# A hybrid encoder block on eight cores: VectorE's program of the first stage in another order, and GpSimd's pooling sums in six parts

**Trace summary.** How to read it: one execution, slowest core, us unless ns; L and a number is a source line. 1 busy time by engine, 2 the same in 40 slices (tenths; PEclk the granted TensorE clock), 3 DMA queues, 4 the chain that set the end, 5 groups by cost and what they waited for, 6 DMA issues and landing times.

```text
span 480.5 us, 7494 instructions; the slowest of 8 cores (476.0 to 480.5 us)
## 1 busy us (share of the span) xinstructions
PE 427.6 (89%) x2930; PEld 386.9 (81%) x2930; DVE 327.2 (68%) x480; ACT 257.9 (54%) x426; POOL 164.6 (34%) x130
## 2 busy tenths in 40 slices
PE   9996098996791999999969989999999999999994
PEld 8786088985571777677549979999999999999993
DVE  4749999796692377877898976655555565556642
ACT  4674556653491678788925655444444444444441
POOL 0045765550489434345814421212121121211201
PEclk9998578998997899999959989999999999999996
DMA  7999886800390000000114546655566565554002
GB/s 187 290 319 317 245 200 183 213 10 0 62 287 26 0 1 0 1 2 0 45 47 128 177 132 184 190 193 182 175 195 194 181 180 193 192 180 132 1 1 87
DMA packets 20646, 64.08 MB, mean 133 GB/s; under 512 B 2788, under 2 KB 3812, under 8 KB 19716
## 3 DMA queue, kind: packets, MB, share of 16 engines
q1 hardware_dynamic: 20612, 63.61, 44.5%
HBM read 62.55 MB, written 1.05 MB: 132 GB/s over the span
## 4 chain that ended last, share of the span: by engine, by line
PE 61%; DVE 20%; POOL 5%; DMA 5%; issue 5%; ACT 2%; SPq 2%; ACTq 0%; POOLq 0%; DVEq 0%
PE ps L70 15%; PE ps L72 15%; PE ps L71 14%; DVE ssh L454 4%; DMA x_tok<-in_x_tok 4%; PE ps L1028 3%; PE ps L1030 2%; PE ps L1029 2%; PE ps L1017 2%; PE ps L1018 2%; PE ps L974 2%; POOL window_sums L1501 2%; DMA wp_raw<-in_w_pool 1%; DVE mx L1312 1%; SPq L242 1%
## 5 line engine op out<-in xcount | busy, mean ns | idle before, releaser
L951 POOL TENSOR_TENSOR silu<-silu,rs 128x256 f32<-128x256 f32 x22 | 31.0, 1409 | 151.2 <-ACT silu L1282 151.2
L1176 ACT ACTIVATE probs<-ps 128x512 f32<-128x512 f32 (+1 forms) x68 | 40.6, 598 | 28.0 <-PE ps L1018 27.1
L854 POOL TENSOR_TENSOR p_lo<-probs,p_hi 128x512 fp32r<-128x512 f32 (+1 forms) x29 | 37.6, 1301 | 42.3 <-ACT p_hi L65 42.1
L560 POOL TENSOR_TENSOR x_lo<-ws_raw,rounded 128x1024 fp32r<-128x1024 f32 x14 | 33.8, 2438 | 52.3 <-ACT rounded L65 52.3
L65 ACT ACTIVATE rounded<-ws_raw 128x1024 fp32r<-128x1024 f32 (+1 forms) x36 | 36.0, 1018 | 29.0 <-PE ps L72 26.7
L854 DVE TENSOR_TENSOR p_lo<-probs,p_hi 128x512 fp32r<-128x512 f32 (+1 forms) x39 | 30.9, 800 | 24.2 <-ACT p_hi L65 24.0
L1028 PE MATMUL ps<-p_hi,v_hi 128*128 128x512 f32 (+1 forms) x68 | 29.9, 440 | 15.9 <-POOL p_lo L854 9.7
L65 ACT ACTIVATE p_hi<-probs 128x512 fp32r<-128x512 f32 (+1 forms) x68 | 42.2, 626 | 0.0
L70 PE MATMUL ps<-wkv_hi,rounded 128*128 128x256 f32 x112 | 34.8, 311 | 2.6 <-POOL x_lo L560 2.6
L1307 DVE TENSOR_REDUCE mx<-ps 128x1 f32<-128x1024 f32 x24 | 29.0, 1217 | 7.9 <-PE ps L974 7.8
L71 PE MATMUL ps<-wkv_lo,rounded 128*128 128x256 f32 x112 | 33.7, 301 | 0.0
(11 more groups left out here) (274 smaller groups left out, 1575.8 us busy)
## 6 DMA issues: line engine op xcount, KB each, us to landing
ws_raw<-in_w_stream SPq DMA_DIRECT2D x74, 512.0 KB, 4.5
x_tok<-in_x_tok SPq DMA_DIRECT2D x16, 512.0 KB, 6.4
ws_raw<-in_x_rest SPq DMA_DIRECT2D x7, 1024.0 KB, 13.3
ws_raw<-in_w_qu SPq DMA_DIRECT2D x16, 256.0 KB, 8.1
x_own<-in_x_own SPq DMA_DIRECT2D x4, 288.0 KB, 7.0
q_raw<-in_w_kv SPq DMA_DIRECT2D x2, 512.0 KB, 11.3
rope<-in_rope SPq DMA_DIRECT2D x1, 896.0 KB, 10.7
out_x<-y_out SPq DMA_DIRECT2D x3, 256.0 KB, 2.9
```

The costliest lines, as they stand in the source:

```text
L560: pool.tensor_tensor(lo, raw_tile(t), hi.bitcast(F32), ALU.subtract).then_inc(x_lo_done, 1)
L854: subtract(p_lo[0:r, n % RING, :], probs[0:r, n % P_RING, :], p_hi[0:r, n % RING, :].bitcast(F32), ALU.subtract).then_inc(pool_lo_done if ...
L951: pool.tensor_tensor(silu[:, f % 2, :], silu[:, f % 2, :], rs2[:], ALU.mult).then_inc(scaled_done, 1)
L1176: act.activation(probs[0:r, n % P_RING, :], ps[0:r, 4 + (g + kt) % 2, :], ACT.Exp, scale=SCALE).then_inc(exp_done, 1)
```

**Starting point.**

- median of 3 runs: 483.12 us (481.43, 483.12, 496.57)
- the profiled execution's own time: 482.29 us
- its span on the slowest core (core 1): 480.5 us (all cores 476.0 to 480.5)
- mean granted TensorE clock, cores 0 to 7: 0.937 to 0.944
- busy share of the span: PE 89%, DVE 68%, ACT 54%, POOL 34%

**Task.**

```python
h = rmsnorm(h_res, norm_mix); proj = h @ w_in               # queries 512, keys 128, values 128, pool input u 512
q = rope(rmsnorm(q, q_norm)); k = rope(rmsnorm(k, k_norm))   # per head of 64 channels, EPS = 1e-6
attn = softmax(q k^T / 8) v                                  # 8 query heads, 2 key heads, all tokens see all
# multiscale_pool: four groups of 128 channels of u, centred window of w = 2, 4, 8, 16 positions
pool = (window_sum(u_g, w) / count - u_g) @ w_pool[g]
h_res = h_res + concat(rmsnorm(attn), rmsnorm(pool)) @ w_out
h_res = h_res + (silu(gate) * up) @ w_ffn_down               # gate, up = rmsnorm(h_res) @ w_ffn_in
return rmsnorm(h_res, norm_final)[:, 16:]
```

**Change tried.** VectorE's program of the first stage loses every instruction that adds EPS: `css` is gone, and the squares get a 65th column per head, which ScalarE fills with the deviation squared times 64 EPS, so that the plain sum over 65 has it. The queries' turn (`query_rotate`) moves ahead of the keys' work, their sums behind it; the first rope table is loaded earlier. `key_lo(i-3)` always follows `key_post(i-1)`. For the last two pairs ScalarE scales the values' high part in place of VectorE (`V_ACT`). TensorE's `turn_keys(0)` and the first two score chunks move from the middle of a pair to its end, and `turn_keys(8)`, the chunks and the parts of u come in another order at the end. GpSimd makes four of u's low parts instead of three. `pooling_windows` becomes six parts, run between `p_lo` tiles of steps 0 to 2, and `POOL_FROM` is 4.

```diff
+    q_sq = sb("q_sq", [P, CT, HEADS, HD + 1])
+    k_sq = sb("k_sq", [P, CT, KV, HD + 1])
...
-    U_POOL = (1, 3, 5)
+    U_POOL = (0, 1, 3, 5)
+    V_ACT = PAIRS - 2
...
         def key_square(i):
...
+            if i >= V_ACT:
+                act.wait_ge(rs_done, i + 1)
+                for j in range(n):
+                    act.activation(m.v_hi[0:r, :, tiles(i)[j], 0:HD], both[:, j, 1], ACT.Copy,
+                                   scale=rs[0:r, n0 + j:n0 + j + 1]).then_inc(v_hi_done, 1)
+            act.wait_ge(sd_done, i + 1)
+            act.activation(k_sq[0:r, 0:n, :, HD:], sd[0:r, n0:n0 + n].unsqueeze(2).unsqueeze(3).broadcast_to([r, n, KV, 1]),
+                           ACT.Square, scale=(HD * EPS) ** 0.5)
+            act.activation(k_sq[0:r, 0:n, :, 0:HD], both[:, 0:n, 0], ACT.Square).then_inc(k_sq_done, 1)
...
         for i in range(3, PAIRS):          # ScalarE
             key_square(i - 1)
             if i + 1 < PAIRS:
                 split(tiles(i + 1)[0])
+            key_hi(i - 3)
+            if i + 1 < PAIRS:
                 split(tiles(i + 1)[1])
-            key_hi(i - 3)
...
         def norms(i):                      # VectorE
-            dve.tensor_scalar(css[0:r, n0:n1], ss[0:r, n0:n1], HD * EPS / D, None, ALU.mult)
             dve.reciprocal(rs[0:r, n0:n1], sd[0:r, n0:n1]).then_inc(rs_done, 1)
...
-            link(dve.tensor_reduce(ssh[0:r, 0:n], k_sq[0:r, 0:n], AX.X, ALU.add))
-            for j in range(n):
-                last = dve.tensor_scalar(ssh[0:r, j], ssh[0:r, j], css[0:r, n0 + j:n0 + j + 1], None, ALU.add)
-            last.then_inc(ssh_done, 1)
+            dve.tensor_reduce(ssh[0:r, 0:n], k_sq[0:r, 0:n], AX.X, ALU.add).then_inc(ssh_done, 1)
...
+        query_rotate(0)
+        query_rotate(1)
+        norms(0)
         key_post(0)
+        norms(1)
         key_post(1)
-        query_post(0)
-        query_post(1)
+        query_sums(0)
+        query_sums(1)
...
+            norms(i - 1)
+            key_post(i - 1)
+            key_lo(i - 3)
...
         for i in range(PAIRS):             # TensorE
             for j in range(len(tiles(i))):
                 keys_values(i, j)
-                if i == 3 and j == 0:
-                    turn_keys(0)
-                if i == PAIRS - 2 and j == 0:
-                    pe.wait_ge(k_lo_done, 5)
-                    first_chunk(0)
-                    first_chunk(1)
-            if i >= 3:
+            if i == PAIRS - 2:
+                pe.wait_ge(k_lo_done, 5)
+                first_chunk(0)
+                first_chunk(1)
+            if i >= 2:
                 turn_keys(i - 2)
...
-    POOL_FROM = 8
+    POOL_FROM = 4
+    WINDOWS_AT = ((0, 14), (1, 4), (1, 10), (2, 4), (2, 10), (2, 14))
...
-            pooling_windows(pool, m, window_sums, corr, wp_raw, const_in, windows)
-            pool.sem_inc(pooled, 1)
+            parts = pooling_windows(pool, m, window_sums, corr, wp_raw, const_in, windows, pooled)
             for s in range(STEPS):
                 for kt in range(NKT):
                     if on_pool(NKT * s + kt):
                         low(pool.tensor_tensor, pool, s, kt)
+                    if (s, kt) in WINDOWS_AT:
+                        parts[WINDOWS_AT.index((s, kt))]()
```

More of the change, by code:

```diff
@@ L15 @@
 from contextlib import ExitStack
+from functools import partial
 import numpy as np
@@ L349, in scalar @@
         deviations(1)
+        split(CT + 2)
+        split(CT + 3)
         head_norm(0)
         key_square(1)
[L352 to L354 removed]
         head_norm(1)
[L356 to L358 removed]
         square(3)
@@ L450, in key_post @@
             dve.wait_ge(k_sq_done, i + 1)
-            link(dve.tensor_reduce(ssh[0:r, 0:n], k_sq[0:r, 0:n], AX.X, ALU.add))
-            for j in range(n):
-                last = dve.tensor_scalar(ssh[0:r, j], ssh[0:r, j], css[0:r, n0 + j:n0 + j + 1], None, ALU.add)
-            last.then_inc(ssh_done, 1)
-            for j in range(n):
-                last = dve.tensor_scalar(m.v_hi[0:r, :, t0 + j, 0:HD], v[:, j], rs[0:r, n0 + j:n0 + j + 1], None, ALU.mult)
-            link(last)
+            dve.tensor_reduce(ssh[0:r, 0:n], k_sq[0:r, 0:n], AX.X, ALU.add).then_inc(ssh_done, 1)
+            if i < V_ACT:
+                for j in range(n):
+                    last = dve.tensor_scalar(m.v_hi[0:r, :, t0 + j, 0:HD], v[:, j], rs[0:r, n0 + j:n0 + j + 1], None, ALU.mult)
+                link(last)
+            else:
+                dve.wait_ge(v_hi_done, CT * (i - V_ACT + 1))
             for j in range(n):
@@ L487, in query_post, with query_sums @@
             dve.wait_ge(q_sq_done, j + 1)
-            link(dve.tensor_reduce(ssq[:, j], whole(q_sq[:]), AX.X, ALU.add))
-            dve.tensor_scalar(ssq[:, j], ssq[:, j], css[:, j:j + 1], None, ALU.add).then_inc(q_ssh_done, 1)
             sin = rope_q[:, j, HD:].rearrange("p (b n) -> p b n", b=2).unsqueeze(1).broadcast_to([P, HEADS, 2, HD // 2])
-            link(dve.tensor_tensor(half(q_other[:]), turned(q), sin, ALU.mult))
+            link(dve.tensor_tensor(half(q_other), turned(q), sin, ALU.mult))
             link(dve.tensor_tensor(q, q, rope_q[:, j, 0:HD].unsqueeze(1).broadcast_to([P, HEADS, HD]), ALU.mult))
-            dve.tensor_tensor(whole(q_rot[:, j]), q, whole(q_other[:]), ALU.add).then_inc(q_added, 1)
+            link(dve.tensor_tensor(whole(q_rot[:, j]), q, whole(q_other), ALU.add))
+        def query_sums(j):
+            dve.wait_ge(q_eps_done, 1)
+            dve.tensor_reduce(ssq[:, j], q_sq[:, j], AX.X, ALU.add).then_inc(q_ssh_done, 1)
         def query_reciprocal(j):
-            dve.wait_ge(q_added, j + 1)
             dve.wait_ge(q_head_sd, j + 1)
@@ L693, in tensor @@
         pool_input(3)
-        pe.wait_ge(k_post, PAIRS)
+        turn_keys(PAIRS - 1)
+        pool_input(4)
         first_chunk(2)
-        pool_input(4)
+        pool_input(5)
+        pe.wait_ge(k_lo_done, PAIRS)
         first_chunk(3)
-        pool_input(5)
-        turn_keys(PAIRS - 1)
         pool_input(6)
-        pe.wait_ge(k_lo_done, PAIRS)
         for c in range(HG, 2 * HG):
@@ L1486, in link, with group @@
         pool.wait_ge(chain, n[0])
-    pool.wait_ge(const_in, 32)
     a0, b0 = HALO, HALO + OWN
-    for g, w in enumerate(WINDOWS):
+    def group(g, w):
+        if g == 0:
+            pool.wait_ge(const_in, 32)
         src, have = u[:, g, :], 1
@@ L1505, in pooling_windows, with split_channels, split_weights @@
         link(pool.tensor_tensor(u[:, g, a0:b0], src[:, a0:b0], u[:, g, a0:b0], ALU.subtract))
[L1506 to L1509 removed]
+    def split_channels():
+        link(pool.tensor_copy(m.d_hi, u[:, :, a0:b0]))
+        link(pool.tensor_tensor(m.d_lo, u[:, :, a0:b0], m.d_hi.bitcast(F32), ALU.subtract))
+    def split_weights():
+        link(pool.tensor_copy(m.wp_hi, wp_raw[:]))
+        link(pool.tensor_tensor(m.wp_lo, wp_raw[:], m.wp_hi.bitcast(F32), ALU.subtract))
+        pool.sem_inc(pooled, 1)
+    return (*(partial(group, g, w) for g, w in enumerate(WINDOWS)), split_channels, split_weights)
 def stream_order():
```

92 lines of the change are left out of this document (43 added, 49 removed).

**Estimate beforehand.** PE was taken to bound the kernel outside its waits for key_lo and a GpSimd low part. 482.3 - 18.3 (first stage) - 11.9 (step 0) + 1.0 (VectorE beside the parts) = 453.1; 453 predicted, range 446 to 465.

**Effect.** The kernel now needs 5.2% less time.

The changed kernel takes 456.94 us (median of four runs, 455.82 to 457.43) against 482.27 before; the ratio is 0.948, 95% interval 0.944 to 0.951. It is faster by 25 us; 453 was predicted, with a range of 446 to 465.

A forecast was written before the change was run, and what follows sets the result against it.

The forecast's parts named there:

- What held VectorE: First stage: VectorE's two-element EPS additions last 4.22 and 4.57 us, ending where GpSimd's gapless run ends, and make key_lo late.
- PE goes on at 47.9: First stage, walked from pair 2's data landing: PE resumes after the key_lo wait at 47.9 instead of 59.16, 11.3 us earlier.
- Pairs 4 to 8: First stage, from PE's resumption to the last pair's end: 35.4 us instead of 40.9, a gain of 5.5.
- the first rival: Data or ScalarE set the pace behind pair 3; pairs 4 to 8 and the tail stay as long: 462 us, chance 0.20.
- The tail: Last projection to first score, 27.6 us for 20.54 of work: half of 7 us waiting goes, a gain of 3.5.
- Step 0: First score to step 1: PE's 9.7 us wait for GpSimd's low part goes, 34.8 becomes 22.9, a gain of 11.9.
- The parts: Six window-sum parts in steps 0 to 2 slow VectorE's low parts by 1.0 us in all, bounds 0 and 2.
- The second rival: In steps 1 and 2 the parts delay GpSimd's low parts and PE waits, some 10 us: 463 us, chance 0.12.
- The reordering: First stage: earlier rope table and queries' turn cost nothing to 1 us; moved turn_keys and chunks taken at 0.
- The slower rival: GpSimd's run holds the next VectorE instruction, the reduction, instead; first stage gains nothing: about 493 us, chance 0.03.
- the first two stretches: Start to the turn of pair 1's keys, then to the last projection: gains of 11.3 and 5.5 us predicted.
- the hand-offs: First stage: some twenty steps between engines of 0.1 us each, 2.0 us taken off the gain.

**Why the prediction was right, and where not.**

- **What held VectorE.** Right, and shown from both sides: taken away alone it gives 15 us, put back in two forms it costs 8 and 6, and a reduction in its place costs nothing.
- **PE goes on at 47.9.** It did between 46.5 and 49.3, by core; the walk from the data's arrival held, and the profiled core is the latest of the eight.
- **Pairs 4 to 8.** 35.9 us for 35.4. The transfers kept up, 306 to 337 GB/s for the 317 assumed, so the first rival fell. PE stood 0.8 of the 35.9 us.
- **The tail.** This is the step that failed. "GpSimd's fourth low part of u costs it one 2.4 us instruction where its next input is not there" costed GpSimd and not ScalarE, whose rounding of that tile now waits for GpSimd's product with the gains, with a root of the critical path behind it in the same list. 3.5 us were promised; none came on the core that sets the time, and 2.2 in the median of the eight. Half of the idle time was a guess, and luckily near: with the additions gone and the old order kept the tail is 3.3 us shorter than before (24.5 against 27.8). The new order gave that away on the slowest core, and with the root moved the kernel gained 4.9.
- **Step 0.** 12.7 for 11.9, and the stall returns with the sums whole.
- **The parts.** The mechanism was right and the size off: 2.5 to 4.0 us for 1.0. Low parts were the term, and a product of four elements on the path was left out; PE's wait behind it is 1.3 us. The second rival named the right place but a price of 10, and its sign in the trace, a wait for GpSimd's low parts, is not there.
- **The reordering** was costed at nothing apart from its share in the walk. The change without it is as fast, so its gain of some 3 us at the turn of pair 1's keys is about what the tail loses on the slowest core.
- **The slower rival** fell with the reductions.

The span gained 25.7 us for 29.2. Of the difference the tail made 3.7 and the parts 1.5, less 0.8 that step 0 and 0.7 that the rest gave beyond their terms; the first two stretches missed 1.9, about the 2.0 set down for the hand-offs, but no run shows that hand-offs are what took them.

**What to carry to other kernels.**

A two-element instruction on VectorE can stand for ten microseconds while GpSimd works without a gap, and the trace shows it as a long duration, not as a wait; look for small operands with long means, compare their ends with GpSimd's, and fold the work into a reduction or into another engine. When a small job is given to an idle engine, follow who waits for its result and what stands behind that wait in the same list; one root of 0.2 us behind a rounding cost 5 us here. Edits that each look useful should be taken apart: two of them carried this change, and the rest became worth some 5 us only after one instruction was moved. And stages should be compared over all cores, since the slowest core of one kernel need not be like the slowest of another.

**What was not expected of the hardware.**

The length of the hold: up to a whole run of GpSimd's instructions (9.88 us over eleven). Sums of two tensors in SBUF were held so as well: in the kernel that had them, one of two elements took 6.00 us, to 66.88, where GpSimd's run ended at 66.86.

```profile
60.88 6.00 DVE L473 TENSOR_TENSOR unused<-k_sq,sd 128x2 f32<-128x2 f32 x1 [3.40 <-ACT k_sq L325]
```
```profile
59.72 2.34 POOL L587 TENSOR_TENSOR q_raw<-q_rot,rsq 128x256 f32<-128x256 f32 x4
62.00 4.86 POOL L579 TENSOR_TENSOR x_lo<-ws_raw,rounded 128x1024 fp32r<-128x1024 f32 x2
```

It isn't always the whole run. In the kernel before, the `css` product ahead of the first additions of the earlier trace rows took 2.25 us, to 50.35, about where the first of the two low parts of the earlier trace rows ends (half of 4.84 us behind 47.86 is 50.28), while GpSimd's run went on to 54.98:

```profile
48.10 2.25 DVE L429 TENSOR_SCALAR css<-ss 128x2 f32<-128x2 f32 x1
```

The four-element product at 185.39 us ended at 186.43, inside a run of two low parts of GpSimd from 184.81 to 187.64. What decides how long the hold lasts was not tried.
